# One layer with an S5 branch: the recurrence goes four steps at a time, with hop drives and outputs on TensorE

### What does this kernel compute?

```
h = RMSNorm(x) * (1 + scale1) + shift1
u_a, u_b, z_ga, z_gb = split(h @ w_in)                 # 1024, 1024, 2048, 2048 columns
# S5 branch: 64 groups of 16 channels, 64 complex states each, discretised (a, bb)
bu = einsum('btgc,gpc->btgp', u_a, bb)                 # complex
h_t = a * h_(t-1) + bu_t                               # associative scan over t; the sample group starts from h0
y = real part of einsum('btgp,gcp->btgc', h_t, c) + d_skip * u_a
z = gelu(y);  y_a = z * sigmoid(z @ w_glu + b_glu)
# pooling branch: y_b from u_b, causal means over 2/4/8/16 rows
merged = sigmoid(z_ga) * (y_a @ p_a) + sigmoid(z_gb) * (y_b @ p_b)
x += gate1 * (merged @ w_o)
h2 = RMSNorm(x) * (1 + scale2) + shift2
x += gate2 * PEER(h2)                                  # 8 heads x top 16 of 16384 single-neuron experts
y = RMSNorm(x)                                         # also returned: last S5 states, last pooling rows
```

### What does the change do?

S5 now advances in hops of four steps, 64 hops of the prompt in each pass (and 8 of the sample sequences, one hop each, in p=0). While the first pass's input projection runs, VectorE makes powers of A times B and of A times C, and TensorE turns the former and forms the four taps of the response of outputs to inputs within a hop (`responses`, `inputs_turn`). GpSimd's queue stores the tables to HBM, and in both passes they come back as slabs through the weight ring (4 of 1 MB, 8 of 0.5 MB). `s5_in` runs once for each of four units in a pass and adds four products per hop; `unit` scans 64 hop ends with A to the fourth; `s5_out` forms the outputs of one of eight blocks of groups from the four taps on the inputs and from the state at the hop's start. The skip term goes into the first tap, and ScalarE applies the GELU from PSUM for each block. The loads of the pooling rows and weights move behind the ninth gate slab.

The diff, cut to its core ("..." where lines are left out, old functions among them that stand above):

```diff
 L = 64
-CHUNKS = TP // L
+HOP = 4
+HOPS = (TP // HOP + SEQS, TP // HOP)
...
+S5_W, S5_H, S5_CARRY = US, US + 2048, US + 4400
+HELD = 1 + HOPS[0]
+S5_K = BB
+SAMPLE_END, SAMPLE_DRIVE = E + 6144, E + 6656
+B_POWER = GA + 6144
+C_POWER = (GA + 8192, GA + 10240, GA, GA + 2048, MG)
+B_TURNED = (MG + 2048, GA + 4096)
+TABLES_AFTER = (2, 5, 8, 11)
+IN_AFTER = ({0: 1, 2: 2, 3: 3}, {0: 1, 2: 2, 4: 3})
+OUT_AFTER = ({1: 0, 2: 1, 3: 2, 4: 3, 5: 4, 6: 5, 7: 6, 8: 7}, {2: 0, 3: 1, 5: 2, 6: 3, 7: 4, 8: 5, 10: 6, 11: 7})
...
+            def table_slab(src):
+                slab(src, 0)
+                free_at[-1] = ("product_done", used["product_done"].n + 1)
...
-                    sp.dma_start(A[0:SEQS * BUF, POOLROWS:POOLROWS + W], i_["state_pool"].rearrange("s r c -> (s r) c")
-                                 ).then_inc(s["pool_in"], 16)
-                    sp.dma_start(V(WPOOL[0], 2048), i_["w_pool"]
-                                 ).then_inc(s["wpool_in"], 16)
+                    sp.wait_ge(s["cpow_stored"], 16 * 2 * HOP)
+                    for j in range(2):
+                        sp.wait_ge(bcol_stored[j], 16 * HOP)
                 else:
                     for m in range(KW):
...
+                table_slab(in_tables[0])
                 for m in range(KD):
                     if p == 0:
                         whole(w_ada, SH2 + m)
                     whole(w_in, 2 * KD + m)
+                    if m in IN_AFTER[p]:
+                        table_slab(in_tables[IN_AFTER[p][m]])
+                    if m in OUT_AFTER[p]:
+                        table_slab(out_tables[OUT_AFTER[p][m]])
+                    if p == 0 and m == 8:
+                        sp.dma_start(A[0:SEQS * BUF, POOLROWS:POOLROWS + W],
+                                     i_["state_pool"].rearrange("s r c -> (s r) c")).then_inc(s["pool_in"], 16)
+                        sp.dma_start(V(WPOOL[0], 2048), i_["w_pool"]
+                                     ).then_inc(s["wpool_in"], 16)
                 for m in range(4):
                     half(w_glu, m)
...
+            in_parts = in_tables.rearrange("u p (t k w) -> p u t k w", t=HOP, k=2)
+            out_parts = out_tables.rearrange("a p (t k w) -> p a t k w", t=HOP, k=2)
+            for t in range(HOP):
+                pool.wait_ge(s["cpow_ready"], t + 1)
+                for k in range(2):
+                    dma(out_parts[:, :, t, k, :], V3(C_POWER[t + 1] + 1024 * k, NA, 128)
+                        ).then_inc(s["cpow_stored"], 16)
+            for j in range(HOP):
+                pool.wait_ge(s["bcol_ready"], j + 1)
+                for k in range(2):
+                    dma(in_parts[:, :, HOP - 1 - j, k, :], bcol[j % 2][k].rearrange("p (u w) -> p u w", u=NB)
+                        ).then_inc(bcol_stored[j % 2], 16)
             pool.wait_ge(s["state_rows"], 1)
...
-            def s5_in(unit, n):
+            def responses():
+                pe.wait_ge(s["bb_ready"], 1)
+                pe.wait_ge(s["cpow_ready"], HOP - 1)
+                X, Z = pair()
+                pe.wait_ge(s["pair_free"], pairs.step())
+                for t in range(HOP):
+                    for a in range(NA):
+                        for k in range(2):
+                            for b in range(NB):
+                                i = NB * a + b
+                                last = mm((X, Z)[t // 2][32 * b:32 * b + 32, 256 * (t % 2) + 32 * a:256 * (t % 2) + 32 * a + 32],
+                                          bpow[k][:, i, :], cpow[t][k][:, i, :], start=k == 0, stop=k == 1)
+                last.then_inc(s["pair_full"], 1)
+            def inputs_turn(j):
+                if j > 0:
+                    pe.wait_ge(s["bpow_ready"], j)
+                for k in range(2):
+                    X, Z = pair()
+                    turn([((X, Z)[a // 4][:, 128 * (a % 4):128 * (a % 4) + 128],
+                           bpow[k][:, 4 * a:4 * a + 4, :].rearrange("p a b -> p (a b)")) for a in range(NA)])
+            def s5_in(u, p):
+                n = HOPS[p]
+                slot = arrived()
                 pe.wait_ge(s["pair_free"], pairs.n + 2)
                 pairs.step()
-                for u in (unit, unit + 1):
-                    for j in range(2):
-                        for k, out in enumerate(states(u, n)):
+                for j in range(2):
+                    for k, out in enumerate(states(n)):
+                        for t in range(HOP):
                             for b in range(NB):
                                 rows = slice(32 * b, 32 * b + 32)
-                                last = mm(out[:, b, n * j:n * j + n], BBT[k][rows, 2 * u + j, :],
-                                          ustage[rows, 2 * u + j, 0:n], start=True, stop=True)
+                                last = mm(out[:, b, n * j:n * j + n], in_table[slot][rows, t, k, j, :],
+                                          hops(uaT[p][rows, 2 * u + j, :])[:, :, t], start=t == 0, stop=t == HOP - 1)
                 last.then_inc(s["pair_full"], 1)
...
+            def s5_out(a, p):
+                n, u, j = HOPS[p], a // 2, a % 2
+                if j == 0:
+                    pe.wait_ge(s["h_ready"], h_in.step())
+                slot = arrived()
+                if y_out.n > 0:
+                    pe.wait_ge(s["y_free"], y_out.n)
+                y_out.step()
+                y, drive = hops(YBANK[:, 0:HOP * n]), hops(uaT[p][:, a, :])
+                for lag in range(HOP):
+                    for b in range(NB):
+                        rows = slice(32 * b, 32 * b + 32)
+                        mm(y[rows, :, lag:HOP], fir[:, lag, a, rows], drive[:, :, 0:HOP - lag],
+                           start=lag == 0, stop=False)
+                for t in range(HOP):
+                    for k in range(2):
                         for b in range(NB):
-                            rows, col = slice(32 * b, 32 * b + 32), n * (NB * j + b)
-                            last = mm(YBANK[rows, n * a:n * a + n], CTT[k][:, a, rows], h[:, col:col + n],
-                                      start=k == 0, stop=k == 1)
-                last.then_inc(s["y_done"], 1)
+                            rows = slice(32 * b, 32 * b + 32)
+                            last = mm(y[rows, :, t], out_table[slot][:, t, k, rows], HB[u % 2][k][:, NB * j + b, 0:n],
+                                      start=False, stop=t == HOP - 1 and k == 1)
+                last.then_inc(s["y_made"], 1)
             def s5(p):
...
+                pe.wait_ge(s["ua_ready"], p + 1)
+                s5_in(0, p)
+                for m in range(KD):
+                    if p == 0:
+                        ada()
+                    main16(hT[p])
+                    if m in IN_AFTER[p]:
+                        s5_in(IN_AFTER[p][m], p)
+                    if m in OUT_AFTER[p]:
+                        s5_out(OUT_AFTER[p][m], p)
...
+                if m == TABLES_AFTER[0]:
+                    responses()
+                if m in TABLES_AFTER:
+                    inputs_turn(TABLES_AFTER.index(m))
             s5(0)
...
             def s5(p):
...
+                for m in range(KD):
+                    if p == 0:
+                        ada(SH2 + m)
+                    read(mT[p][:, m, :], ACT.Sigmoid)
+                    if m in OUT_AFTER[p]:
+                        act.wait_ge(s["y_made"], ys.step())
+                        fn(uaT[p][:, OUT_AFTER[p][m], :], YBANK[:, 0:NP[p]], ACT.Gelu).then_inc(s["y_free"], 1)
+                act.wait_ge(s["y_free"], ys.n)
+                act.sem_inc(s["z_ready"], 1)
...
+            def squared():
+                did(tt(pw[2], pw[0], pw[0], ALU.mult))
+                did(tt(pw[3], pw[1], pw[1], ALU.mult))
+                did(tt(pw[4], pw[0], pw[1], ALU.mult))
+                settle()
+                did(tt(pw[0], pw[2], pw[3], ALU.subtract))
+                did(ts(pw[1], pw[4], 2.0, None, ALU.mult))
+                settle()
...
-            def carry(hr, hi, cr, ci, w, br, bi):
+            t1, t2, t3, t4 = (V3(PH + 1024 * j, 32, 32) for j in range(4))
+            def times_a(x, y):
+                did(tt(t1, x, bc(abr, 2, 32), ALU.mult))
+                did(tt(t2, y, bc(abi, 2, 32), ALU.mult))
+                did(tt(t3, x, bc(abi, 2, 32), ALU.mult))
+                did(tt(t4, y, bc(abr, 2, 32), ALU.mult))
+                settle()
+            for t in range(HOP):
+                times_a(cpow[t][0], cpow[t][1])
+                did(tt(cpow[t + 1][0], t1, t2, ALU.add))
+                did(tt(cpow[t + 1][1], t4, t3, ALU.subtract))
+                if t == 0:
+                    pf.settle()
+                settle()
+                dve.sem_inc(s["cpow_ready"], 1)
+            X, Z = take()
+            for h, src in enumerate((X, Z)):
+                for b in range(NB):
+                    rows = slice(32 * b, 32 * b + 32)
+                    last = cp(fir[rows, 2 * h:2 * h + 2, :, rows],
```

(207 more changed lines are left out.)

25 lines of the change are left out of this document (5 added, 20 removed).

### Where does the old version spend its time?

One profiled execution on the slowest core, in us unless ns is written; L12 is line 12 of the kernel. 1 busy time (PEld: TensorE's weight loads), 2 busy tenths in 40 slices (PEclk: granted clock), 3 DMA queues, 4 the chain that ended last, 5 costly groups with the idle time before them and its releaser, 6 DMA issues.

```text
span 4072.5 us, 50915 instructions
## 1 busy us (share of the span) xinstructions
PE 3708.0 (91%) x21387; PEld 3131.3 (77%) x21387; DVE 2501.6 (61%) x4074; ACT 301.4 (7%) x767; POOL 760.5 (19%) x627
## 2 busy tenths in 40 slices
PE   6899799999997889969995779999998998999998
PEld 4677577777786778867884668888787887888887
DVE  3319920012489985676888867666667666666665
ACT  1010010011000010001001210000000000000000
POOL 1000000000000012242232224222323222232321
PEclk9899899999998899989997999999999999999999
DMA  9564345475342259998777889999999999999996
GB/s 327 220 252 177 127 169 187 175 258 198 136 145 99 87 230 400 421 377 329 300 310 261 289 314 421 421 421 421 418 421 416 421 421 401 421 421 421 419 403 263
DMA packets 204459, 1254.17 MB, mean 308 GB/s; under 512 B 19991, under 2 KB 53263, under 8 KB 53942
## 3 DMA queue, kind: packets, MB, share of 16 engines
q1 hardware_dynamic: 84631, 611.24, 38.7%
q0 software_dynamic: 85360, 613.98, 36.9%
q10 hardware_dynamic: 34240, 25.69, 2.0%
HBM read 1224.65 MB, written 26.54 MB: 307 GB/s over the span
## 4 chain that ended last, share of the span: by engine, by line
PE 39%; DMA 37%; DVE 19%; issue 4%; POOL 1%; ACT 0%; DVEq 0%; SPq 0%; POOLq 0%; ACTq 0%
PE banks L596 27%; DMA arena<-peer_v,arena 23%; DMA arena<-peer_u,arena 12%; PE banks L892 6%; DVE arena L1299 3%; DVE arena L1289 2%; PE banks L619 2%; PE banks L578 1%; DMA arena<-w_ada 1%; DVE arena L1961 1%; POOL arena L526 1%; PE banks L921 1%; DVE arena L1587 1%; DVE arena L1958 1%; DVE arena L1597 0%
## 5 line engine op out<-in xcount | busy, mean ns | idle before, releaser
L892 PE MATMUL banks<-arena 128*128 128x256 f32 x8192 | 1801.3, 382 | 78.5 <-DVE arena L1985 59.0
L892 PEld LDWEIGHTS banks<-arena 128*128 128x128 f32 x8192 | 1567.7, 192 | 304.4 <-issue 87.8
L596 PE MATMUL banks<-arena 128*128 128x256 f32 (+1 forms) x6432 | 1524.8, 398 | 11.5 <-DMA arena<-w_out 6.2
L596 PEld LDWEIGHTS banks<-arena 128*128 128x128 f32 x6432 | 1225.6, 192 | 276.3 <-issue 12.5
L1299 DVE SCALAR_TENSOR_TENSOR arena<-arena 128x2048 f32<-128x2048 f32 x285 | 670.1, 2351 | 384.6 <-DMA arena<-peer_v,arena 382.9
L1289 DVE SCALAR_TENSOR_TENSOR arena<-arena 128x2048 f32<-128x2048 f32 x288 | 654.5, 2291 | 231.7 <-DMA arena<-peer_u,arena 226.6
L526 POOL DMA_INDIRECT arena<-peer_u,arena x288 | 410.7, 1426 | 1921.7 <-DVE arena L1289 898.0
L526 POOL DMA_INDIRECT arena<-peer_v,arena x288 | 324.5, 1127 | 815.2 <-DVE arena L1299 739.8
L578 PE MATMUL banks<-arena 128*128 128x128 f32 (+4 forms) x413 | 73.2, 311 | 90.4 <-DVEq L1270 42.1
L1165 ACT ACTIVATE arena<-banks 128x256 f32<-128x256 f32 x128 | 48.8, 384 | 1392.4 <-PE banks L892 1392.4
L986 ACT ACTIVATE arena<-banks 128x288 f32<-128x288 f32 (+1 forms) x160 | 63.6, 398 | 1020.1 <-PE banks L596 1008.2
(11 more groups left out here) (275 smaller groups left out, 1624.5 us busy)
## 6 DMA issues: line engine op xcount, KB each, us to landing
arena<-peer_ut SPq DMA_DIRECT2D x128, 1024.0 KB, 9.3
arena<-peer_vd SPq DMA_DIRECT2D x128, 1024.0 KB, 9.1
arena<-w_ada SPq DMA_DIRECT2D x96, 1024.0 KB, 7.2
arena<-w_in SPq DMA_DIRECT2D x96, 1024.0 KB, 4.9
arena<-w_out SPq DMA_DIRECT2D x32, 1024.0 KB, 9.0
arena<-peer_wq SPq DMA_DIRECT2D x32, 1024.0 KB, 4.8
arena<-w_proj_b SPq DMA_DIRECT2D x16, 1024.0 KB, 5.1
arena<-w_proj_a SPq DMA_DIRECT2D x16, 1024.0 KB, 8.1
```

Source lines behind the costliest of these rows:

```text
L596: last = mm(out, w, src[:, b, :], start=k == 0, stop=k == len(blocks) - 1)
L892: last = mm(dense_out(m), slab16[j][:, k, :], rows[:, k, :], start=k == 0, stop=k == KD - 1)
```

### How long did it take before?

| | us |
|---|---|
| median of 3 runs | 4076.77 (4071.74 to 4079.26) |
| span of the profiled execution | 4072.5 |
| TensorE matmul busy | 3708.0 (91%) |
| VectorE busy | 2501.6 (61%) |
| ScalarE busy | 301.4 (7%) |
| GpSimd busy | 760.5 (19%) |
| HBM read, over the span | 1224.65 MB, 307 GB/s with what is written |
| chain that ended last | PE 39%, DMA 37%, DVE 19%, issue 4% |

### What was expected?

VectorE was taken to set the pace where the change acts, TensorE's work afterwards. The first pass ends about 6 us later (10 gained, 16 lost), the second gains some 14: net about 10, 4066 us, range 4040 to 4096.

### What happened to the run time?

Run time went down by 1.2%.

The changed kernel takes 4027.16 us (median of 4 runs, 4023.7 to 4033.97), the kernel before in the same measurement 4076.08 us: ratio 0.9882, 95% interval 0.9868 to 0.9895. It is 49 us (1.2%) faster, where 10 were forecast. The spans of the profiled executions, 4021.9 and 4072.5 us, differ by 50.6 us.

What follows compares the result with a forecast made beforehand.

Steps and rivals of the forecast that it cites:

- The cause: S5 of both passes: VectorE's units hold up TensorE; with four units a pass, both stretches become TensorE's own work.
- what follows moves along: After the second pass's S5: what comes behind, gathers included, shifts with the stage's end.
- The outputs: TensorE's output blocks in S5, eight per pass: 43 us in the first pass, 39 in the second.
- The taps: Within an output block: 32 added instructions, on average 2.5 times as wide, about 3 us.
- The slab: S5 of the second pass: 16 slabs at 7.76 us each, 124 us on TensorE.
- The old stage: S5 of the second pass before the change: about 193 us, to become 179, some 14 us gained.
- The first pass: S5 gains 10 us (206 against 216), the projection before it loses 16, so the pass ends about 6 us later.
- the last 40 us of the old stage: First pass's S5 before the change: TensorE nearly full until 463 us, then waits 40 us for VectorE's last units.
- The tables in the projection: First pass's input projection: responses about 10 us and three more turns of the inputs 6 us, 16 us lost on TensorE.
- The strongest way to slower: Outputs in both passes: taps' 32-row column tiles run one after another, 14 us more per pass, about 4095 us.
- The lower end: Outputs in both passes: the taps' column tiles overlap fully, time about 4040 us.
- the matmuls on the states: Within an output block: 64 instructions at 1.08 us per 32, 2.4 us with 72 columns.

### Why the prediction fell short: right cause, wrong prices

**The cause was right.** The forecast said that VectorE's units hold TensorE up in S5 of both passes and that TensorE's own work is what remains. In the second pass's S5 VectorE set the pace: 16 units of some 10.5 us, and the end of the work before them, kept it busy 191 of 205 us, and TensorE waited 41.5 us for it, its granted clock falling to 0.85. With four units instead of 16 the stage takes 159.6 us, 45.6 less. This is the main cause of the 49 us gained. With scans repeated until the four units were about as long as the sixteen had been (VectorE busy 182 us), the waits came back (53.3 us) and the kernel took 4096.2 us; with units only twice as long it took 4030.7 us, as without. The expectation that what follows moves along was right too: 49.5 us at the stage's end, 50.6 at the end of the span.

**The outputs were mis-sized: the step that failed.** The largest wrong term of the sum is the price of an output block on TensorE. The forecast gave an output block 5.4 us in the first pass and 4.9 in the second, 43 and 39 us in all. Measured are 2.52 and 2.26, so 20 and 18. The row under it, an old `s5_out` of 32 instructions in 1.08 us, was one that ran after a wait. The windows view of the kernel before, of that line's instructions alone (length, busy PE, PEld, PEclk, DMA share, GB/s), shows it beside one of the first pass:

```profile
1290.74:1291.82 1.08, 1.08 (x32) 0.84 (x32) 0.50 0.03 8
...
299.00:301.00 2.00, 0.65 (x32) 0.49 (x32) 1.00 0.87 258
```

At a granted clock of 0.50 (1.2 GHz, after 12.8 us of waiting) it took 1.08 us, at 1.00 (2.4 GHz) 0.65. The price of a stage that waits was carried into one that does not. The same instructions take 0.65 us later in the second pass as well (at 1301.86 us). The taps were sized from the same row, about 3 us; at full clock they took 1.50 and 1.35. That the four column groups (each the 32 output rows that such a matmul writes) work at once is shown: one after another at a slab's 216 ns for 256 columns, a block of the first pass would take 8.7 us (an estimate), and it took 2.52; with the same matmuls ordered group by group a block took 6.99 and 6.26 us, and the kernel 4092.2.

**The slab was mis-sized too.** The forecast took 7.76 us for a slab of the second pass, from a stretch of two slabs in 15.52. Those multiply 288 columns; a slab of 256 takes 6.91 us in the same view, and 7.10 in the changed stage (start, us, what; the kernel before, then the changed one):

```profile
1157.04 6.91 PE banks L596 x32
1356.23 7.10 PE banks L642 x32
```

Two slabs behind waits took 9.3 and 8.9 us, so the sixteen took 117 us where 124 were forecast. Outputs and slabs together were 28 us too high. Against that stand inputs of 19 us instead of 16, with the first at half clock, and 5.7 us that the sum left out: waits of 4.6 and transposes of 1.1. So the stage took 159.6 us instead of 179.

**The old stage was cut too short.** It begins at 1264.5 us, with state inputs made while VectorE still worked on the last head; the forecast counted from about 1276, 193 us instead of 205. The 14 us forecast, 12 from the start and 19 from a new stage of 159.6 instead of 179 make about 45.

**The first pass came out even, by two errors against each other.** S5 was to gain 10 us and gained 31.1 (215.9 to 184.75): outputs of 20 instead of 43 us. The forecast read the last 40 us of the old stage as waiting; TensorE was busy for 14.5 of them, and its waits in the whole stage were 34 us. They are gone, for 2.6 us more of its own work. The tables in the projection were to cost 16 us and cost 30.2. The forecast had the work of the 512 short instructions of the responses at 10 us; it is 6.7, but 10.3 us of waits within them were not seen coming. Cut into four parts behind four slabs, the same instructions wait 0.9 us and the kernel takes 4016.5 us. A further 3.9 us TensorE waits for VectorE's copies of the taps. The turns of the inputs are four in this stretch, not the three that were priced at 6 us, and account for the other 9.3 or so. That these two errors nearly cancelled is luck.

**Both ends of the range.** The strongest way to slower, the column groups one after another, put 14 us more on each pass and 4095 us. It did not come. With the output blocks ordered group by group the kernel took 4092.2 us. The number is near by luck, for the outputs then cost 32 to 36 us more in each pass than side by side. The lower end, about 4040, stood for column groups that overlap fully. That overlap came, and the kernel is 13 us below it: the matmuls on the states, priced at 2.4 us a block, took 1.0, and the slabs and the old stage were off as said.

### What carries over to other kernels?

Before a row becomes a price, look at the granted clock of that instruction's own stretch and at its shape: behind a wait the same work cost 1.7 times as much here, and a change that removes the wait removes that too. When work moves off the engine that sets the pace, count the whole stage between two fixed points in both kernels. Matmuls of narrow outputs should change the column group with every instruction (2.8 times here), and a long run of very short ones is better cut up between wide ones (10.7 us here).

### What did the runs show of the hardware that was not expected?

TensorE seems to have run out of instructions. The timeline of the changed kernel shows the responses in groups of 102, 128, 128, 128 and 26 matmul instructions, each with a weight load, so that a gap comes at every 256 instructions; the gaps are 0.4, 5.2, 3.2 and 1.5 us, where 128 matmul instructions take 1.3 us at a granted clock of 1.00 and 1.9 at 0.50. They vanish, but for 0.9 us, when slabs stand between the parts. The profile names no releaser, but its DMA packets bear the reading out. The queue "q8 instruction" moves 176 packets of 16 KB in the span, one for every 252 of TensorE's 44,406 instructions, and such a packet starts at 166.85, 173.20, 178.11 and 181.70 us: each of the four gaps ends 2.2 to 2.6 us after one has started. In the three long gaps the DMA engines were busy to 1.00, 0.26 and 0.00. So the longest came where other transfers were thickest; that they made it long was not tested. The Trainium skill, "Runtime: NRT & Kernel Launch", section Instruction fetch mechanics, says that instructions come in blocks of 256 and that crossing a block is mostly hidden. The spacing agrees; hidden it was not.

ScalarE, which now alternates between two functions, reloads its table for each output block (1.28 us each way) and is busy 335 instead of 301 us. It never was what TensorE waited for in the second pass's S5.
